# Joined operands in the down products, a narrow last norm and a reordered start in a kernel of two networks

## The chip, the cores and the metric

The kernel runs on one core of a Trainium2 chip. The metric is device time in microseconds (us) of one execution; the lower the better. A profiled execution gives times of each instruction on TensorE (PE), VectorE (DVE), ScalarE (ACT), GpSimd (POOL) and the DMA queues; SyncE (SP) only issues DMAs here.

## The reference

Two networks in a row, on 256 tokens of width 1024, all in float32.

```
x = first_block(x, meta_tokens, ...)     # h = rmsnorm([16 meta tokens, x]); proj = h @ w_in; split in
                                         # u_pool, z_pool, q, k, v, z_attn, f_logit (8 columns), g_pool, g_attn
                                         # pooled linear map, forgetting attention, gates, w_out, rmsnorm
return second_block(x, mem, ...)

# second_block, two layers of this form, ffn1 and ffn2 in each, so four FFNs (a1, a2, b1, b2):
x = x + 0.5 * swiglu(rms_norm(x, g1), w_gu, w_down)   # w_gu 1024 x 5632, w_down 2816 x 1024
x = x + mixer(rms_norm(x, g)) @ w_out                 # gated delta net (a) or latent attention (b), and memory attention
x = x + 0.5 * swiglu(rms_norm(x, g2), w_gu, w_down)
return rms_norm(x, final_norm)

def swiglu(x, w_gu, w_down):
    gate, up = split(x @ w_gu, 2)
    return (silu(gate) * up) @ w_down
```

## The kernel before, in words

Activations lie feature by token: `x[:, m, :]` is a tile of 128 features by 256 tokens, eight tiles. A product in nearly full float32 is made from rounded parts: every weight block w is split into `w_hi` (ACT, line 534) and `w_lo` = w - `w_hi` (DVE, line 1012), every activation likewise, and the sum hi·hi + lo·hi + hi·lo is accumulated in PSUM. `triple` (lines 1900 to 1904) does this with three matmuls of 256 columns. `project_halves` (lines 1922 to 1933) does it with two: with the weight part `w_hi` it streams the activation's hi and lo parts side by side, 512 columns, into both halves of a PSUM bank (the joined operand), and with `w_lo` it streams the hi part alone into the lower half. Whoever reads the bank must add the halves: for the gate and up products, ACT copies the upper half (`take_low`), DVE adds the lower (line 1315) and multiplies by the norm's `rstd` (line 1317).

Weights come as a stream of slabs, two units each, into a ring of four raw slabs (SP queue). A unit is 8 blocks of 128 x 128, or 11 in the down products. There are four places for split units (`RING`). `slot(u)` on ACT splits `w_hi` of unit u+4 once unit u was used; `slot(u)` on DVE splits `w_lo` of unit u+3. PE waits for `lo_ready` of a unit, then multiplies. Results go in turn to four PSUM banks `main[t % 4]`; `bank_of(t)` waits until the result four tiles back was taken (`evac`). All engines run fixed programs in written order, joined by semaphores; no scheduler moves anything.

The stages that the change touches are these.

- The start: ACT and DVE make the hi and lo parts of the eight token tiles (`xg`, lines 552 and 1046), and between them the squares and their sum for the norm (lines 548 and 1041). PE makes the forget product of 8 columns with `wf` (into bank 0, which it begins only when the constants are there), then the norm's sum over features (line 1940), then units 0 to 39 of `w_in`, with the attention of the first network between them from unit 12 on.
- Unit 32 (`POOL_AT`): four pooled products with their own weights, into the main banks; DVE takes them at line 1174.
- An FFN: 44 gate and up tiles, then 8 down tiles of 22 blocks each, with `triple` on `h_hi`, `h_lo`. `residual` (DVE line 1289, ACT line 548 and 552) adds each down tile to x and makes the next stage's parts and squares at once; the next product begins with the tiles it has, and waits for the eighth last.
- The last FFN, b2: PE makes the first units before `rstd` of its norm is known; the results wait in the four banks.
- The end: squares of x are summed (`acc`), line 1940 sums them over features into 128 equal rows of 256, ACT takes the root (line 558), DVE the reciprocal (line 1051), DVE scales eight tiles (line 1759), and each goes out as one DMA of 128 KB (line 512).

## Time and profile before

| what | us |
|---|---|
| median of 3 runs | 1251.57 (1250.9 to 1253.28) |
| the profiled execution | 1253.48 |
| its span, first to last instruction | 1251.7 |
| PE busy | 1221.9 (98%) |
| DVE busy | 938.6 (75%) |
| ACT busy | 744.2 (59%) |
| DMA | 209.99 MB, mean 168 GB/s |
| mean granted TensorE clock | 0.991 of 2.4 GHz |

The table is read from the top: the engine with the largest share is the one whose pauses matter. A matmul's duration in the rows includes its way through the array and overlaps the next one; what a matmul costs in a full stretch is the distance between starts.

### The profile page before, as it was taken

How to read it: one execution, taken by the hardware profiler on the slowest of the kernel's cores; microseconds unless marked ns; L12 is line 12 of the kernel's file. 1: busy time of each engine (PE TensorE's matmuls, PEld its weight loads, DVE VectorE, ACT ScalarE, POOL GpSimd, SP SyncE). 2: the span in 40 equal slices, each digit the busy share in tenths (PEclk: the TensorE clock that was granted, in tenths of full speed). 3: DMA queues.
4: the chain of work that ended last, by engine and by line, in shares of the span. 5: the costliest groups of instructions: out<-in, count | busy, mean ns of one | idle time of the engine just before them, and what ended most of it. 6: DMA issues, size and time to landing. Idle time of an engine off the chain costs nothing.

```text
span 1251.7 us, 23696 instructions
## 1 busy us (share of the span) xinstructions
PE 1221.9 (98%) x8600; PEld 1138.7 (91%) x8600; DVE 938.6 (75%) x1602; ACT 744.2 (59%) x1199; POOL 97.6 (8%) x106
## 2 busy tenths in 40 slices
PE   7999999999999998999999999999999999999996
PEld 6899999988899998989888899988899988788996
DVE  7576789988865888567888866888875777888853
ACT  7454556777754677456777645666654556666531
POOL 7261000000000014400000000000000010000000
PEclk9999999999999999998999999999999999999999
DMA  8534645555664444113455643555663423455721
GB/s 340 183 136 144 203 168 174 205 193 182 232 223 140 138 161 152 35 35 135 170 200 180 252 173 110 198 196 188 210 227 126 160 87 116 169 199 179 264 96 34
DMA packets 48983, 209.99 MB, mean 168 GB/s; under 512 B 3446, under 2 KB 6020, under 8 KB 44436
## 3 DMA queue, kind: packets, MB, share of 16 engines
q1 hardware_dynamic: 47424, 204.42, 46.6%
q10 hardware_dynamic: 1492, 4.68, 1.0%
q8 instruction: 42, 0.69, 0.2%
q14 instruction: 25, 0.20, 0.0%
HBM read 207.99 MB, written 1.10 MB: 167 GB/s over the span
## 4 chain that ended last, share of the span: by engine, by line
PE 92%; DVE 5%; DMA 1%; issue 1%; ACT 1%; DVEq 0%; ACTq 0%
PE main L1929 25%; PE main L1902 15%; PE main L1904 15%; PE main L1903 15%; PE main L1931 13%; DVE w_lo L1012 1%; PE side L2009 1%; DVE cy L1418 1%; PE main L2343 1%; PE side L1983 1%; PE main L2218 1%; PE side L2218 1%; PE main L2525 1%; PE main L2529 1%; PE main L2527 1%
## 5 line engine op out<-in xcount | busy, mean ns | idle before, releaser
L1929 PE MATMUL main<-xg,w_hi 128*128 128x512 f32 x1376 | 483.5, 394 | 3.0 <-DVE w_lo L1012 2.5
L1012 DVE TENSOR_TENSOR w_lo<-raw,w_hi 128x1024 fp32r<-128x1024 f32 (+2 forms) x364 | 468.7, 1296 | 7.1 <-ACT w_hi L534 6.1
L534 ACT ACTIVATE w_hi<-raw 128x1024 fp32r<-128x1024 f32 (+2 forms) x364 | 402.8, 1109 | 105.7 <-PE main L1904 100.0
L1931 PE MATMUL main<-xg,w_lo 128*128 128x256 f32 x1376 | 386.6, 281 | 0.0
L1929 PEld LDWEIGHTS main<-xg,w_hi 128*128 128x128 f32 x1376 | 259.0, 188 | 63.0 <-DVE w_lo L1012 2.8
L1931 PEld LDWEIGHTS main<-xg,w_lo 128*128 128x128 f32 x1376 | 259.4, 188 | 0.1
L1902 PE MATMUL main<-h_hi,w_hi 128*128 128x256 f32 x704 | 198.5, 282 | 0.1
L1903 PE MATMUL main<-h_hi,w_lo 128*128 128x256 f32 x704 | 198.1, 281 | 0.0
L1904 PE MATMUL main<-h_lo,w_hi 128*128 128x256 f32 x704 | 198.1, 281 | 0.0
L1902 PE MATMUL main<-xg,w_hi 128*128 128x256 f32 (+1 forms) x624 | 181.2, 290 | 1.5 <-DVE y L1174 0.9
L1903 PE MATMUL main<-xg,w_lo 128*128 128x256 f32 (+1 forms) x624 | 176.5, 283 | 0.0
L1904 PE MATMUL main<-xg,w_hi 128*128 128x256 f32 (+1 forms) x624 | 176.4, 283 | 0.0
L1902 PEld LDWEIGHTS main<-h_hi,w_hi 128*128 128x128 f32 x704 | 132.5, 188 | 1.1 <-issue 0.9
L1904 PEld LDWEIGHTS main<-h_lo,w_hi 128*128 128x128 f32 x704 | 132.5, 188 | 0.0
L1903 PEld LDWEIGHTS main<-h_hi,w_lo 128*128 128x128 f32 x704 | 132.5, 188 | 0.0
L1902 PEld LDWEIGHTS main<-xg,w_hi 128*128 128x128 f32 x624 | 118.5, 190 | 2.8 <-DVE y L1174 1.1
L1904 PEld LDWEIGHTS main<-xg,w_hi 128*128 128x128 f32 x624 | 118.6, 190 | 0.0
L1903 PEld LDWEIGHTS main<-xg,w_lo 128*128 128x128 f32 x624 | 118.2, 189 | 0.4
L552 ACT ACTIVATE xg<-x,par 128x256 fp32r<-128x256 f32 (+2 forms) x56 | 28.0, 509 | 101.1 <-DVE x L1289 90.3
L1289 DVE SCALAR_TENSOR_TENSOR x<-main,x 128x256 f32 (+1 forms) x40 | 17.0, 425 | 88.6 <-PE main L1904 88.6
L1315 DVE TENSOR_TENSOR hid<-main,hid 128x256 f32<-128x256 f32 x86 | 36.5, 424 | 50.8 <-ACT hid L723 50.6
L737 ACT ACTIVATE h_hi<-hid 128x256 f32 (+1 forms) x86 | 36.0, 419 | 55.2 <-DVE hid L1332 55.2
(435 smaller groups left out, 1696.0 us busy)
## 6 DMA issues: line engine op xcount, KB each, us to landing
raw<-in_w_gu_a SPq DMA_DIRECT2D x44, 1024.0 KB, 5.2
raw<-in_w_gu_b SPq DMA_DIRECT2D x44, 1024.0 KB, 5.2
raw<-in_w_down_a SPq DMA_DIRECT2D x16, 1408.0 KB, 6.0
raw<-in_w_down_b SPq DMA_DIRECT2D x16, 1408.0 KB, 6.0
raw<-in_w_in SPq DMA_DIRECT2D x16, 1024.0 KB, 5.4
raw<-in_w_in_a SPq DMA_DIRECT2D x13, 1024.0 KB, 5.2
raw<-in_w_gates SPq DMA_DIRECT2D x4, 1024.0 KB, 5.2
raw<-in_w_up SPq DMA_DIRECT2D x4, 1024.0 KB, 5.2
```

What stands on the lines that cost most here:

```text
L534: act.activation(w_hi[:, u % RING, 0:n], raw[:, s % RAW, u % 2, 0:n], ACT.Copy).then_inc(hi_ready, 1)
L552: act.activation(dst, src, ACT.Copy, scale=g).then_inc(xh_ready, 1)
L737: act.activation(h_hi[:, row, :], hid[:, t % 2, :], ACT.Copy).then_inc(h_hi_ready, 1)
L1012: return dve.tensor_tensor(dst, src, hi.bitcast(F32), ALU.subtract)
L1289: dve.scalar_tensor_tensor(xm, main[(t + m) % 4][:, 0:SEQ], alpha, xm, ALU.mult, ALU.add).then_inc(evac, 1)
L1315: dve.tensor_tensor(dst, main[(t0 + n) % 4][:, 0:SEQ], dst, ALU.add).then_inc(evac, 1)
L1902: pe.matmul(dst, a_hi, b_hi, start=first, stop=False)
L1903: pe.matmul(dst, a_lo, b_hi, start=False, stop=False)
L1904: return pe.matmul(dst, a_hi, b_lo, start=False, stop=last)
L1929: pe.matmul(bank[:, :], piece(w_hi, u, k), xg[:, :, k, 0:SEQ], start=k == 0, stop=k == KC - 1, skip_group_check=True)
L1931: ins = pe.matmul(bank[:, 0:SEQ], piece(w_lo, u, k), xs_hi[:, k], start=False, stop=k == KC - 1, skip_group_check=True)
L2218: ins = pe.matmul(dst[:, i * P:(i + 1) * P], lhs(i), rhs(i), start=first, stop=True, skip_group_check=not first)
```

## The change

It has seven parts. (1) The down products of all four FFNs use the joined form: `h_both` holds `h_hi` and `h_lo` in one tensor, each block is one matmul of 512 columns and one of 256, and DVE's `residual` has two instructions, one for each half of the bank. (2) In b2 the first four gate and up tiles use `triple` again (`joined_halves`), so that DVE takes them with one instruction each and ACT copies nothing. (3) The start: the token tiles are split without squares between; squares (`sq_in`) and their sum come later, between the first weight splits; the root's table is loaded at the very start by a dummy; the forget weights lie in `par`; the forget product goes to side bank 2 and does not wait for the constants; unit 0's weights come as two DMAs and are split in halves; ACT and DVE split six and six units ahead of the loop; two constant DMAs move to SP's queue behind the first four slabs. (4) The pooled products go to side banks 0 and 1. (5) At unit 12 the maxima of the first head come ahead of a weight split; ACT's sine moves from unit 7 to 10. (6) The last norm sums into 2 columns (token on partition), ACT's root and DVE's reciprocal work on 128 x 2, and two matmuls spread the result over features. The gain is multiplied into `scaled` by ACT during the down products. (7) The output goes out in three DMAs of 4, 2 and 2 tiles, behind three multiplications.

```diff
-            ("forget", 1), ("in1", 31), ("pool", 4), ("gates", 8), ...
+            ("forget", 1), ("in1", 31), ("gates", 8), ...
+STORES = (slice(0, 4), slice(4, 6), slice(6, 8))
-        h_hi, at = place("h_hi", free0, [P, FT, SEQ], F32R)
-        h_lo, at = place("h_lo", at, [P, FT, SEQ], F32R)
+        h_both, at = place("h_both", free0, [P, 2, FT, SEQ], F32R)
+        h_hi, h_lo = h_both[:, 0], h_both[:, 1]
+        def joined_halves(which, t, i=0):
+            return which != "b2" or t >= 2 or not isinstance(i, int)
+        def pool_tile(g):
+            return side[g // 2][:, g % 2 * SEQ:(g % 2 + 1) * SEQ]
@@ SP
-            for j in range(RAW):
+            sp.dma_start(raw[:, 0, 0, 0:KC * P], dram["w_in1"][0][:, 0, :]).then_inc(first_in, 16)
+            sp.dma_start(raw[:, 0, 1, 0:KC * P], dram["w_in1"][0][:, 1, :]).then_inc(landed[0], 16)
+            for j in range(1, RAW):
                 load(j)
+            sp.dma_start(pos[:, :], dram["pos"]).then_inc(pos_in, 16)
+            sp.dma_start(const[:, K_ROT:], dram["const"][:, K_ROT:]).then_inc(mask_in, 16)
...
-            for m in range(KC):
-                sp.wait_ge(out_ready, m + 1)
-                sp.dma_start(out[m], x[:, m, :]).then_inc(stored, 16)
+            for j, rows in enumerate(STORES):
+                sp.wait_ge(out_ready, j + 1)
+                sp.dma_start(out[rows].rearrange("m p n -> p m n"), scaled[:, rows, :]).then_inc(stored, 16)
@@ ACT, the start
+            act.activation(root[:, 0:1], one_c, ACT.Sqrt, bias=eps_c)
             for k in range(KC):
-                square_free(k)
                 scale_hi(xg_hi[:, k, :], x0[:, k, :], gain("in1", k))
-                square(x0[:, k, :], TOK, k)
...
+            for i in range(2):
+                half = slice(i * KC * P // 2, (i + 1) * KC * P // 2)
+                act.activation(w_hi[:, 0, half], raw[:, 0, 0, half], ACT.Copy).then_inc((half_hi, hi_ready)[i], 1)
+            for u in range(1, RING + 2):
+                if u < 3:
+                    rows = slice((u - 1) * KC // 2, u * KC // 2)
+                    act.activation(sq_in[:, rows, :], x0[:, rows, :], ACT.Square).then_inc(sq_ready, u)
                 split_hi(u)
+            root_of("in1", TOK)
@@ DVE, residual
+                if halves is not None:
+                    dve.scalar_tensor_tensor(xm, bank[:, SEQ:2 * SEQ], alpha, xm, ALU.mult, ALU.add)\
+                       .then_inc(half_added, 1)
+                    dve.wait_ge(half_added, KC * halves + m + 1 + off)
+                dve.scalar_tensor_tensor(xm, bank[:, 0:SEQ], alpha, xm, ALU.mult, ALU.add).then_inc(evac, 1)
@@ DVE, first tiles of b2 (the same for hid)
-                    both_halves(gate_n[:, t % 2, :], 2 * t, i)
+                    if joins:
+                        both_halves(gate_n[:, t % 2, :], 2 * t, i)
+                    else:
+                        taken(gate_n[:, t % 2, :], t0 + 2 * t, rstd[:, 0:SEQ]).then_inc(evac, 1)
@@ DVE, the end
+            dve.reciprocal(rstd[:, 0:2], root[:, 0:2]).then_inc(rstd_ready, 1)
+            dve.tensor_scalar(spread_r[:, 0, :], ident, rstd[:, 0:1], None, ALU.mult).then_inc(spread_ready, 1)
+            for rows in STORES:
+                dve.tensor_tensor(scaled[:, rows, :], scaled[:, rows, :],
+                                  side[2][:, 0:SEQ].unsqueeze(1).to_broadcast([P, n, SEQ]), ALU.mult).then_inc(out_ready, 1)
@@ PE
-            pe.wait_ge(const_in, 16)
-            bank = bank_of(0)
+            bank = side[2]
...
-            norm_sum("in1", TOK)
+                    if u == 2:
+                        pe.wait_ge(const_in, 16)
+                        norm_sum("in1", TOK)
...
-                                ins = triple(bank[:, 0:SEQ], piece(w_hi, u, b), piece(w_lo, u, b),
-                                             h_hi[:, k, :], h_lo[:, k, :], k == 0, k == FT - 1)
+                                pe.matmul(bank[:, :], piece(w_hi, u, b), h_both[:, :, k, :], start=k == 0,
+                                          stop=k == FT - 1, skip_group_check=True)
+                                ins = pe.matmul(bank[:, 0:SEQ], piece(w_lo, u, b), h_hi[:, k, :], start=False,
+                                                stop=k == FT - 1, skip_group_check=True)
```

On PE, at the end of a down tile's loop and of the program (`h_hi`, `h_lo`, `h_both` are the FFN's hidden tiles), the rows before are these.

```order
L1902 MATMUL main<-h_hi,w_hi 128x256
L1903 MATMUL main<-h_hi,w_lo 128x256
L1904 MATMUL main<-h_lo,w_hi 128x256
L2179 REGISTER_ALU
L2179 COMPARE_AND_BRANCH
L1940 MATMUL side<-acc,const 128x256
```

And in the changed kernel:

```order
L2269 MATMUL main<-h_both,w_hi 128x512
L2271 MATMUL main<-h_both,w_lo 128x256
L2260 REGISTER_ALU
L2260 COMPARE_AND_BRANCH
L2686 MATMUL side<-const,acc 128x1 x2
L2690 MATMUL side<-const,sq 128x1 x2
L2695 MATMUL side<-spread_r,const 128x128 x2
```

Three matmuls for a block became two, and the one sum of the norm became three pairs of narrow matmuls.

On DVE, at the first tiles of b2, from the reciprocal of its norm on (`gate_n` and `hid` are the gate and the up result), before:

```order
L1051 RECIPROCAL rstd<-root 128x256
L1315 TENSOR_TENSOR gate_n<-main,gate_n 128x256
L1317 TENSOR_TENSOR gate_n<-gate_n,rstd 128x256
L1315 TENSOR_TENSOR hid<-main,hid 128x256
L1317 TENSOR_TENSOR hid<-hid,rstd 128x256
L1332 TENSOR_TENSOR hid<-hid,gate_s 128x256
L1012 TENSOR_TENSOR h_lo<-hid,h_hi 128x256
L1315 TENSOR_TENSOR gate_n<-main,gate_n 128x256
L1317 TENSOR_TENSOR gate_n<-gate_n,rstd 128x256
L1012 TENSOR_TENSOR w_lo<-raw,w_hi 128x1024
```

And in the changed kernel:

```order
L1086 RECIPROCAL rstd<-root 128x256
L1175 TENSOR_TENSOR gate_n<-main,rstd 128x256
L1175 TENSOR_TENSOR hid<-main,rstd 128x256
L1395 TENSOR_TENSOR hid<-hid,gate_s 128x256
L1047 TENSOR_TENSOR h_both<-hid,h_both 128x256
L1175 TENSOR_TENSOR gate_n<-main,rstd 128x256
L1047 TENSOR_TENSOR w_lo<-raw,w_hi 128x1024
```

Three instructions fewer stand between the reciprocal and the weight split.

On DVE at the start (`sq_in` holds all squares, `w_lo` the low part of a unit), the changed kernel has:

```order
L1081 SCALAR_TENSOR_TENSOR xg<-x_97,par,xg 128x272 x7
L1047 TENSOR_TENSOR w_lo<-raw,w_hi 128x512 x2
L1047 TENSOR_TENSOR w_lo<-raw,w_hi 128x1024
L1158 TENSOR_TENSOR sq_in<-sq_in 128x1088
L1047 TENSOR_TENSOR w_lo<-raw,w_hi 128x1024
L1161 TENSOR_TENSOR sq_in<-sq_in 128x544
L1163 TENSOR_TENSOR acc<-sq_in 128x272
L1047 TENSOR_TENSOR w_lo<-raw,w_hi 128x1024 x3
L1086 RECIPROCAL rstd<-root 128x272
```

Before, each of the eight `xg` rows had a row `L1041 TENSOR_TENSOR acc<-acc,sq 128x272` behind it, two splits followed, and then the reciprocal; the sums now lie among six splits.

## Rows read from the trace of the kernel before

**Rows 1.** The page: busy time by engine, and the chain that ended last.
```profile
PE 1221.9 (98%) x8600; PEld 1138.7 (91%) x8600; DVE 938.6 (75%) x1602; ACT 744.2 (59%) x1199; POOL 97.6 (8%) x106
PE 92%; DVE 5%; DMA 1%; issue 1%; ACT 1%; DVEq 0%; ACTq 0%
```

**Rows 2.** Timeline (start us, duration us, engine, line, op): gate and down of a1.
```profile
225.94 0.40 PE L1929 MATMUL main<-xg,w_hi 128*128 128x512 f32 x1
...
349.29 0.28 PE L1902 MATMUL main<-h_hi,w_hi 128*128 128x256 f32 x1
...
412.23 0.28 PE L1902 MATMUL main<-xg,w_hi 128*128 128x256 f32 x1
```

**Rows 3.** Timeline where a down stage ends: a1, a2, b1.
```profile
412.56 0.42 DVE L1289 SCALAR_TENSOR_TENSOR x<-main,x 128x256 f32 x1 [2.48 <-PE main L1904]
414.01 0.48 DVE L1046 SCALAR_TENSOR_TENSOR xg<-x,par,xg  x1 [1.03 <-ACT xg L552]
414.71 0.28 PE L1902 MATMUL main<-xg,w_hi 128*128 128x256 f32 x1
...
778.28 0.39 PE L1902 MATMUL main<-xk_hi,w_hi 128*128 128x256 f32 x1
...
982.13 0.48 DVE L1046 SCALAR_TENSOR_TENSOR xg<-x,par,xg  x1 [1.11 <-ACT xg L552]
```

**Rows 4.** Timeline of the start.
```profile
4.71 1.28 ACT L552 ACT_TABLE_LOAD   x1 [4.71 <-DMA x<-in_x]
6.01 0.52 ACT L552 ACTIVATE xg<-x,par 128x272 fp32r<-128x272 f32 x1
7.09 0.43 DVE L1041 TENSOR_TENSOR acc<-acc,sq 128x272 f32<-128x272 f32 x1
8.08 0.60 PE L1902 MATMUL main<-xg,wf_hi 128*128 128x272 f32 x1 [8.08 <-DMA const<-in_const]
8.47 0.43 PE L1903 MATMUL main<-xg,wf_lo 128*128 128x272 f32 x1
13.94 0.39 PE L1903 MATMUL main<-xg,wf_lo 128*128 128x272 f32 x1
15.23 0.38 PE L1902 MATMUL main<-xg,w_hi 128*128 128x256 f32 x1 [0.33 <-DVE w_lo L1012]
```

**Rows 5.** Timeline at units 12 and 13.
```profile
60.70 0.97 PE L1963 MATMUL side<-k,qz 128*128 128x144 f32 x4 [0.78 <-DVE small L1084]
64.60 0.55 PE L1983 MATMUL side<-const,s 128*128 128x128 f32 x3
```

**Rows 6.** Timeline at the pooled products.
```profile
132.04 0.28 PE L1904 MATMUL main<-pool_lo,w_hi 128*128 128x256 f32 x1
133.18 0.38 PE L1902 MATMUL main<-xg,w_hi 128*128 128x256 f32 x1 [0.87 <-DVE y L1174]
```

**Rows 7.** Timeline of the first tiles of b2.
```profile
1061.31 0.42 DVE L1315 TENSOR_TENSOR gate_n<-main,gate_n 128x256 f32<-128x256 f32 x1
1066.12 1.22 DVE L1012 TENSOR_TENSOR w_lo<-raw,w_hi 128x1024 fp32r<-128x1024 f32 x1
1067.40 0.50 PE L1929 MATMUL main<-xg,w_hi 128*128 128x512 f32 x1 [2.49 <-DVE w_lo L1012]
1068.91 0.63 PE L1929 MATMUL main<-xg,w_hi 128*128 128x512 f32 x1
1072.11 0.47 PE L1929 MATMUL main<-xg,w_hi 128*128 128x512 f32 x1
```

**Rows 8.** The end: timeline, and the output DMAs' time to landing.
```profile
1241.12 0.42 DVE L1289 SCALAR_TENSOR_TENSOR x<-main,x 128x256 f32<-128x256 f32 x1 [6.50 <-PE main L1904]
1245.60 3.26 DVE L1759 SCALAR_TENSOR_TENSOR x<-x,par,rstd 128x256 f32<-128x256 f32 x8
...
DMA to landing us min/median/max: 1.7/1.8/1.9
```

**Rows 9.** Windows on PE: stretch, busy (count), granted clock, DMA share, GB/s.
```profile
560.00:570.00 10.00, 10.00 (x46) 0.51 0.01 2
```

More of the change, by code:

```diff
@@ L756, in ffn @@
                 else:
+                    act.activation(root[:, 0:1], one_c, ACT.Sqrt, bias=eps_c)
                     for m in range(KC):
@@ L996, in _ @@
             ffn("b2")
-            root_of("end2", SEQ)
+            act.wait_ge(ss_ready, NORM["end2"] + 1)
+            act.activation(root[:, 0:2], side[3][:, 0:2], ACT.Sqrt, bias=eps_c, scale=1.0 / D).then_inc(root_ready, 1)
+            act.wait_ge(rstd_ready, NORM["end2"] + 1)
+            act.activation(spread_r[:, 1, :], ident, ACT.Copy, scale=rstd[:, 1:2]).then_inc(spread_ready, 1)
         @block.vector
@@ L1350, in ffn, with down @@
                 u0, t0 = first_unit("w_down_" + which), FIRST_TILE["down_" + which]
-                def down(m, i=0):
+                def down(m, i=0, summed=True):
                     slot(u0 + 2 * m, i * 8)
                     unit_done(u0 + 2 * m + 1, i * 8)
-                    residual(m, t0, then, 0.5, i, 4)
+                    residual(m, t0, then, 0.5, i, 4, halves=f, summed=summed)
                     slot(u0 + 2 * m + 1, i * 8)
@@ L2067, in _ @@
                     for j in range(2):
[L2068 removed]
                         unit_begin(first_unit("w_pool") + j)
[L2070 removed]
+                        for i in range(2):
                             g = 2 * j + i
[L2072 removed]
+                            ins = triple(pool_tile(g), piece(w_hi, first_unit("w_pool") + j, i),
                                          piece(w_lo, first_unit("w_pool") + j, i),
@@ L2169, in turn @@
                     for j in range(4):
-                        project_halves(u0 + j, bank_of(t0 + j, i * 4), i * 4, first if j == 0 else None)
+                        if which == "b2" and first is not None:
+                            project(u0 + j, bank_of(t0 + j)[:, 0:SEQ], xs_hi, xs_lo, 0, first if j == 0 else None)
+                        else:
+                            project_halves(u0 + j, bank_of(t0 + j, i * 4), i * 4, first if j == 0 else None)
                         if first is not None and j == (2 if which == "b2" else 0):
@@ L2599, in _ @@
             ffn("b2")
-            norm_sum("end2")
+            c = SQ0["end2"] + KC - 1
+            pe.wait_ge(acc_done, c)
+            for t in range(2):
+                pe.matmul(side[3][:, t:t + 1], acc[:, t * P:(t + 1) * P], ones[:, 0:1], start=t == 0, stop=False,
+                          skip_group_check=True)
+            pe.wait_ge(sq_ready, c + 1)
+            for t in range(2):
+                ins = pe.matmul(side[3][:, t:t + 1], sq[:, c % 2, t * P:(t + 1) * P], ones[:, 0:1], start=False,
+                                stop=True, skip_group_check=True)
+            ins.then_inc(ss_ready, 1)
+            pe.wait_ge(spread_ready, 2)
+            for t in range(2):
+                ins = pe.matmul(side[2][:, t * P:(t + 1) * P], ones, spread_r[:, t, :], start=True, stop=True)
+            ins.then_inc(rows_ready, 1)
 def _units(units):
```

154 lines of the change are left out of this document (95 added, 59 removed).

## The prediction

> **What bounds the kernel.** I read the page's busy times first. PE is busy 1221.9 of 1251.7 us and the chain that ended last is PE for 92% [rows 1]; DVE's 75% and ACT's 59% are cover. So time can come from two places only: from the distance between the starts of matmuls in full stretches, and from the 30 us in which PE stands. The timeline says where it stands. It does not begin before 8.08 us (and then waits for the constants), and is ready for the first large product at 15.23 [rows 4]; it pauses for 0.87 us at the pooled products [rows 6], for 2.49 us in b2 [rows 7], and after the last down product for the 10.6 us from 1241.12 to the span's end at 1251.7 [rows 8]. The reader should check each part of the change against this list. PE's duration column does not serve here: a matmul of 256 columns is shown with 0.28 us and of 512 with 0.39 or 0.40, which would make a triple 0.84 and a pair 0.68 and promise 704 x 0.16 = 113 us. They overlap; only starts count.
>
> **Down products.** Both forms stand in one FFN. The 44 gate and up tiles of a1 are 352 joined pairs between 225.94 and 349.29, 123.35 us, less about 0.35 for the norm's sum among them: 0.3494 us a pair. The 8 down tiles are 176 triples from 349.29 to 412.23, 62.94 us: 0.3576 each, of which about 0.28 us in all is pauses at loop turns that stay (my estimate from a start that comes 0.2 us late once a turn), so 0.356 [rows 2]. The difference is 0.0066 us a block, and the four FFNs have 4 x 176 = 704 blocks: 4.6 us. From below: were the pauses of the loop to go as well, 704 x 0.0082 = 5.8 us; from above, nothing, if the joined form is no faster in this stage. Weights split by ACT and DVE do not bind: DVE waited 2.48 us for PE at the last tile [rows 3], and gets one more instruction of 0.42 us per tile of 7.8 us.
>
> That per-matmul overhead is also a subject of the Trainium skill. Its page "TensorE: Matmul & The Clock Gate", section "Wait — 56ns, not 53.3ns?", says that a warm matmul costs its columns at 2.4 GHz and about 2.5 ns. By this rule a joined pair would save one such 2.5 ns, 1.8 us over 704 blocks in place of 4.6. The rows do not agree with it in size: a third of 0.356 is 119 ns where the rule gives 109. I go by the rows.
>
> **What the second residual instruction costs.** After a down stage the next product needs the eighth tile of `xg` for its last block. In a1 the residual starts at 412.56 and the low part is ready at 414.01 + 0.48 = 414.49; PE wants it at 414.71, so 0.22 us are free. The second instruction with its wait takes 0.46 (0.42 and a semaphore's 0.04). PE then waits 0.24 and loses some more at restart: 0.3. In a2 PE already is late (778.28 where eight steps of 0.356 would have put it some 0.2 earlier), so all 0.46 is added. In b1 the operand is there at 982.61, PE wants it at about 982.74: 0.4. Together 1.15 us lost [rows 3]. Bounds: 0 if the slack is larger than I read it, 4 x 0.5 = 2 us.
>
> **The start.** Before, the table load of 1.28 us begins only when the tokens land at 4.71, the first hi part is made at 6.01, and DVE gives 0.50 + 0.43 us to each tile because of the sum; PE waits until 8.08 for the constants and runs the 24 forget matmuls at 0.227 us from start to start, the half clock level (1.2 GHz), until about 13.9, where the first duration under 0.43 stands; then comes the norm's sum and a wait for `w_lo`, and unit 0 at 15.23 [rows 4]. After: the table is loaded while the tokens travel, hi parts run from 4.71, one each 0.46 us, the forget weights are split by 6.1, and PE starts at 6.2. The tiles come at 0.5 us, PE at the half level takes 3 x 0.227 = 0.68, so PE is its own limit: 6.2 + 8 x 0.68 = 11.65. By then unit 0's half is there: ACT ends its tiles at 8.8 and the half split at 9.3, DVE at about 10.0. So unit 0 begins at 11.65, 3.6 us earlier. Back go 0.35 for the norm's sum, which now lies ahead of unit 2 (its inputs: two squares of 1088 columns on ACT, 1.1 us each, three additions on DVE among the splits, ready at 16.8 where PE wants them at 17.4) and 0.2 because PE still has the half level for its first blocks, if it rises some 5.9 us after PE's first matmul as before. Net 3.0 us. Next in line is `rstd`: ACT's root waits for unit 1 to be used (17.4) and one split, the reciprocal ends at 21.8, the first result is taken at 22.6, and PE needs its bank for unit 4 at 23.5; the split of unit 7 is done at 31.8 and wanted at 33.2. Both have over 0.9 us to spare, so I cost them at nothing; without that cover they cost what they miss. The DMAs moved to SP's queue stand behind four slabs and nobody needs them before POOL's bias tiles. Bounds: 1 us (weights land late, or `rstd` holds a bank) to 5 us (PE gets the full level 3 us sooner, which brings 1.5).
>
> **Unit 12.** PE waits 0.78 us for the maxima [rows 5]. The moved split lets them come 1.2 us sooner, but DVE's own work up to the normalised scores that PE wants at 64.60 is the same in sum, and PE will wait there: nothing, up to 0.8 at best. The sine's move is covered by ACT's idle time.
>
> **Pooled products.** Their banks no longer hold the next one: from 132.04 + 0.12 to 133.18, 1.0 us [rows 6]. What comes next is `w_lo` of the following unit, ready before it is wanted.
>
> **First tiles of b2.** 32 blocks go back to triples: 32 x 0.0066 = 0.2 lost, and `rstd` comes 0.14 later. From the gate's start at 1061.31 to the split at 1066.12 lie 4.81 us. After: start at 1061.45, gate 0.45, hid 0.45, product 0.45, ACT's hi part and DVE's lo part 0.95 with the semaphores, gate 0.45: the split begins at 1064.2, and PE resumes at 1065.45, not at 1067.40: 1.95 us. PE would have been free at 1064.8, so its pause shrinks from about 2.65 to 0.65. After the long pause the granted clock fell: pairs of 0.64 us from 1068.91 to 1072.11, five of them where 0.35 is normal, with the edges 1.6 us [rows 7]. A pause of 0.87 us at 133.18 brought no such fall [rows 6], so I count the 1.6 as gone. Together 3.6 - 0.2 = 3.4 us; bounds 1.7 (the clock falls all the same) and 4.
>
> **The end.** Before: 4.48 us from the residual to the first scaling, 3.26 for the eight, and 2.84 to the end of the span, most of it the last store's 1.8 [rows 8]. After, from the residual's start: 0.88 for two halves, 0.46 square, 0.4 for narrow sums, 0.3 root, 0.2 reciprocal, 0.4 spreading factors, 0.5 for two matmuls, so 3.2; then 1.15 + 0.65 + 0.65 for the three multiplications (1.22 us for 1024 columns stands in rows 7; I take the same rate from PSUM): 5.65. The last store has 256 KB behind 768 KB, 2.2 to landing, and 0.4 to the end: 8.25 where it was 10.6. 2.3 us gained; bounds 0.5 (each small instruction 0.2 dearer, stores that queue) and 3.5.
>
> **Sum.** 4.6 - 1.15 + 3.0 + 1.0 + 3.4 + 2.3 = 13.15 us. The profiled execution took 1253.48 (span 1251.7), 1.9 above the median of the runs. Less 13.15 it would be 1240.3 (span 1238.5); the median 1251.57 becomes 1238.4.
>
> **Rivals.**
> (a) The joined form brings nothing in the down stage: 1238.4 + 4.6 = 1243.0. For it: the pair is faster by 2% only, and the two halves of `h_both` lie farther apart than those of `xg`. Against it: the same instruction forms run at 0.3494 in all of 352 blocks [rows 2]. By the skill's 2.5 ns, in a sentence of its own: 1241.2.
> (b) The start gives back what it gains, `rstd` or a late slab holding PE at unit 4: gain 0 there, 1241.4. For it: ACT's root now stands behind two splits that wait for PE. Against: 0.9 us of slack.
> (c) The half clock level moves. At 560 to 570 PE ran at 0.51 although busy all the time [rows 9]; ten such us cost 5. A shift of the program by some us could make that stretch shorter or longer, or put one at another place: 1238.4 with 2.5 more or less. Against a large effect: the three runs differ by 2.4 us only.
> (d) Slower: the 512-column read over `h_both` takes longer for each block. The sum turns negative when a pair costs more than 0.3494 + (13.15 + 2.5) / 704 = 0.372 us with the margin counted; at 0.375 the kernel takes 1238.4 + 704 x 0.0256 = 1256.4. The pairs of gate and up show no such cost with halves that also lie apart, so 2 in 100.
> (e) It does not do what it says: an instruction order that leaves b2's pause at 2.5 us and the clock's fall: 1238.4 + 3.6 = 1242.0. The order of rows shows three instructions less there, so this is little likely.
>
> **How the numbers follow.** Forecast with its own spread (1236 to 1241): 0.62. (a) 0.09, (b) 0.09, (c) beyond that spread 0.10, (e) 0.05, (d) 0.02, and 0.03 for others. The range takes in (a), (b), (e), the better half of (c), and the bounds of start and end: 1233 to 1244. A change of 0.2%, 2.5 us, is what a measurement of this kernel can tell from none. All cases but (d) and the others end under 1249: faster 0.95, same 0.02, slower 0.03.
>
> **What would show it.** Down tiles at 7.69 us (22 x 0.3494) where they were 7.83; unit 0 at 11 to 12 us; no pause behind the pooled products; in b2 a pause under 1 us and no pairs of 0.64 us after it; some 8.3 us from the last residual to the end; pauses of 0.3 to 0.5 us where the three down stages end. It would be wrong if pairs in the down stage stand at 0.356 or more, if PE waits for a bank at unit 4, or if a stretch at the half level appears where there was none.

## The result, and the profile after

The changed kernel takes 1245.42 us (median of six runs, 1242.98 to 1246.03), the kernel before in the same comparison 1253.15 (1250.9 to 1255.7). The ratio is 0.9937, 95% interval 0.9925 to 0.9948: 7.7 us or 0.6% faster. Forecast were 1238.4 and a gain of 13.15, with a range of 1233 to 1244. The direction was right, the number and the range were wrong.

The profiled execution of the changed kernel took 1242.98 us (span 1241.2), 10.5 less than the profiled one of before (span 1251.7), and is at the same time the fastest of its six. So the miss has two parts to keep apart: what the terms of the sum bring in these two traces (13.15 forecast, 10.5 found), and how far one trace stands for the median (10.5 found, 7.7 in the medians).

The page first, busy time by engine and the chain that ended last, for [rows 1]:

```profile
PE 1216.3 (98%) x7938; PEld 1105.3 (89%) x7938; DVE 945.4 (76%) x1622; ACT 744.6 (60%) x1200; POOL 99.8 (8%) x106
PE 89%; DVE 8%; ACT 1%; issue 1%; DMA 1%; DVEq 0%; ACTq 0%
```

There are 662 matmuls fewer, but busy PE fell by 5.6 us only: this column can't price a matmul form, but the distances of starts can. Timeline of the start, and of the down stage of a1 (start us, duration us, engine, line, op), for [rows 4] and [rows 2]:

```profile
4.89 0.52 ACT L574 ACTIVATE xg<-x,par 128x272 fp32r<-128x272 f32 x1 [1.63 <-DMA par<-in_par]
6.38 0.60 PE L1971 MATMUL side<-xg,wf_hi 128*128 128x272 f32 x1 [6.38 <-DVE wf_lo L1047]
9.27 0.39 PE L1971 MATMUL side<-xg,wf_hi 128*128 128x272 f32 x1
10.88 0.28 PE L1971 MATMUL main<-xg,w_hi 128*128 128x256 f32 x1
...
344.96 0.40 PE L2269 MATMUL main<-h_both,w_hi 128*128 128x512 f32 x1
345.31 0.39 PE L2269 MATMUL main<-h_both,w_hi 128*128 128x512 f32 x1
...
407.10 0.28 PE L1971 MATMUL main<-xg,w_hi 128*128 128x256 f32 x1
```

PE begins at 6.38 where it was 8.08. At about 9.4 us it goes from the half level (1.2 GHz) to the full one. I read this from the rows, since the clock column has 1.00 for the windows from 0 to 20 us in both traces: up to there matmuls of 272 columns start 0.227 us apart and last 0.43, behind it they start 0.125 apart and last 0.29. Unit 0 starts at 10.88, not at 15.23. The down stage, from the first `h_both` row to the first `xg` row behind it, takes 62.14 us where it took 62.94. In this way I read the distance between the two traces at the start of each stage, before minus after:

| where | before | after | ahead by |
|---|---|---|---|
| unit 0 | 15.23 | 10.88 | 4.35 |
| pooled products begin | 130.64 | 126.62 | 4.02 |
| down a1 begins, ends | 349.29, 412.23 | 344.96, 407.10 | 4.33, 5.13 |
| down a2 begins, ends | 712.62, 775.56 | 707.81, 769.95 | 4.81, 5.61 |
| down b1 begins, ends | 917.33, 980.26 | 912.30, 974.44 | 5.03, 5.82 |
| down b2 begins, ends | 1177.98, 1240.92 | 1168.92, 1231.06 | 9.06, 9.86 |
| span ends | 1251.7 | 1241.2 | 10.5 |

(The end of b2's down stage is its last start plus 0.12.) Each down stage gains 0.80, and behind each of the first three about 0.5 goes back. The norm's sum, the next row common to both, stands 4.61, 5.01 and 5.36 ahead. The end of a1's down stage shows why, for [rows 3] (a bracket gives the idle time before and its releaser):

```profile
407.40 0.42 DVE L1338 SCALAR_TENSOR_TENSOR x<-main,x 128x256 f32 x1 [1.77 <-PE main L2271]
407.86 0.42 DVE L1341 SCALAR_TENSOR_TENSOR x<-main,x 128x256 f32 x1
409.47 0.49 DVE L1081 SCALAR_TENSOR_TENSOR xg<-x,par,xg  x1 [1.18 <-ACT xg L574]
410.01 0.38 PE L1971 MATMUL main<-xg,w_hi 128*128 128x256 f32 x1 [0.28 <-DVE xg L1081]
```

There are two residual instructions, 0.46 apart. The low part of `xg` is ready 2.86 us behind the stage's end (407.10) where it was 2.26, and now PE waits for it. The pooled products, for [rows 6], have lost one wait and got a smaller one at the next unit, and a second one stands at 210.15 (the trace of before has no wait there):

```profile
126.62 0.28 PE L1971 MATMUL side<-pool_hi,w_hi 128*128 128x256 f32 x1
127.16 1.21 DVE L1047 TENSOR_TENSOR w_lo<-raw,w_hi 128x1024 fp32r<-128x1024 f32 x1
127.92 0.28 PE L1973 MATMUL side<-pool_lo,w_hi 128*128 128x256 f32 x1
128.52 0.35 PE L1971 MATMUL main<-xg,w_hi 128*128 128x256 f32 x1 [0.32 <-DVE w_lo L1047]
...
210.15 0.36 PE L1971 MATMUL main<-mem_hi,w_hi 128*128 128x256 f32 x1 [0.30 <-DVE w_lo L1047]
```

First tiles of b2, for [rows 7]:

```profile
1056.05 0.42 DVE L1175 TENSOR_TENSOR gate_n<-main,rstd 128x256 f32<-128x256 f32 x1
1056.27 0.28 PE L1973 MATMUL main<-xg,w_hi 128*128 128x256 f32 x1
1056.60 0.49 PE L1998 MATMUL main<-xg,w_hi 128*128 128x512 f32 x1
1058.61 1.22 DVE L1047 TENSOR_TENSOR w_lo<-raw,w_hi 128x1024 fp32r<-128x1024 f32 x1
1059.88 0.50 PE L1998 MATMUL main<-xg,w_hi 128*128 128x512 f32 x1 [0.23 <-DVE w_lo L1047]
1060.33 0.39 PE L1998 MATMUL main<-xg,w_hi 128*128 128x512 f32 x1
```

The pause of 2.49 us is now 0.23, and no row of 0.63 follows; the granted clock is 1.00 in the windows from 1050 to 1080. The end, for [rows 8]:

```profile
1231.26 0.42 DVE L1338 SCALAR_TENSOR_TENSOR x<-main,x 128x256 f32<-128x256 f32 x1 [5.93 <-PE main L2271]
1232.18 0.42 ACT L570 ACTIVATE sq<-x 128x256 f32<-128x256 f32 x1 [6.91 <-DVE x L1341]
1232.65 0.61 PE L2690 MATMUL side<-const,sq 128*128 128x1 f32 x4 [1.08 <-ACT sq L570]
1233.29 0.26 ACT L1030 ACTIVATE root<-side,small 128x2 f32<-128x2 f32 x1 [0.30 <-PE side L2690]
1233.59 0.17 DVE L1821 RECIPROCAL rstd<-root 128x2 f32<-128x2 f32 x1 [1.44 <-ACT root L1030]
1233.79 0.40 ACT L1032 ACTIVATE spread_r<-const,rstd 128x128 f32<-128x128 f32 x1 [0.23 <-DVE rstd L1821]
1235.06 2.42 DVE L1828 TENSOR_TENSOR scaled<-scaled,side 128x1024 f32<-128x1024 f32 x3 [0.98 <-PE side L2695]
...
DMA to landing us min/median/max: 3.0/3.1/3.3
```

From the residual to the first scaling 3.80 us (before 4.48); from there to the end of the span 6.14 (before 6.10), because a store now takes 3.0 to 3.3 us to land where it took 1.7 to 1.9. In all it is 9.94 where it was 10.58 (the page gives the span's end to 0.1 us, so such differences hold to 0.05). Last come the windows on PE (stretch, busy (count), granted clock, DMA share, GB/s), for [rows 9]:

```profile
480.00:490.00 10.00, 9.22 (x66) 0.83 0.32 107
550.00:560.00 10.00, 9.40 (x56) 0.78 0.01 2
560.00:570.00 10.00, 9.79 (x60) 0.71 0.00 0
```

### The profile page after: what moved, and what is told of

Same layout as the page of the kernel before. It is cut to its first block, busy times and chain, and to the rows that moved or that the text cites. A ratio compares the mean times of both kernels' runs of the same rounds, so it can differ in the third digit from the quotient of the medians.

```text
span 1241.2 us, 22479 instructions
## 1 busy us (share of the span) xinstructions
PE 1216.3 (98%) x7938; PEld 1105.3 (89%) x7938; DVE 945.4 (76%) x1622; ACT 744.6 (60%) x1200; POOL 99.8 (8%) x106
## 4 chain that ended last, share of the span: by engine, by line
PE 89%; DVE 8%; ACT 1%; issue 1%; DMA 1%; DVEq 0%; ACTq 0%
PE main L1998 25%; PE main L2269 13%; PE main L2000 13%; PE main L1971 7%; PE main L1973 7%; PE main L2271 7%; PE main L1972 7%; DVE w_lo L1047 2%; DVE cy L1481 2%; PE side L2078 1%; PE main L2426 1%; PE side L2052 1%; PE main L2301 1%; PE side L2301 1%; PE main L2608 1%
## 5 line engine op out<-in xcount | busy, mean ns | idle before, releaser
L1047 DVE TENSOR_TENSOR w_lo<-raw,w_hi 128x1024 fp32r<-128x1024 f32 (+3 forms) x365 | 468.6, 1292 | 7.9 <-ACT w_hi L556 7.1
L1998 PE MATMUL main<-xg,w_hi 128*128 128x512 f32 x1344 | 470.2, 393 | 0.3 <-DVE w_lo L1047 0.2
L2269 PE MATMUL main<-h_both,w_hi 128*128 128x512 f32 x704 | 247.9, 394 | 0.4
L2271 PE MATMUL main<-h_both,w_lo 128*128 128x256 f32 x704 | 199.1, 283 | 0.0
L1971 PE MATMUL main<-xg,w_hi 128*128 128x256 f32 (+1 forms) x656 | 191.0, 291 | 1.3 <-DVE xg L1081 0.9
L1973 PE MATMUL main<-xg,w_hi 128*128 128x256 f32 (+1 forms) x656 | 185.5, 283 | 0.0
L2269 PEld LDWEIGHTS main<-h_both,w_hi 128*128 128x128 f32 x704 | 132.2, 188 | 32.0 <-DVE w_lo L1047 1.6
L2271 PEld LDWEIGHTS main<-h_both,w_lo 128*128 128x128 f32 x704 | 132.4, 188 | 0.0
L767 ACT ACTIVATE h_both<-hid 128x256 f32 (+1 forms) x86 | 36.0, 419 | 54.4 <-DVE hid L1395 54.4
L747 ACT ACTIVATE hid<-main 128x256 f32<-128x256 f32 x84 | 32.1, 382 | 56.4 <-PE main L2000 56.4
L1338 DVE SCALAR_TENSOR_TENSOR x<-main,x 128x256 f32 (+1 forms) x32 | 13.6, 425 | 67.5 <-PE main L2271 67.5
L1081 DVE SCALAR_TENSOR_TENSOR xg<-x,par,xg 128x256 fp32r<-128x256 f32 (+2 forms) x56 | 26.3, 486 | 32.3 <-ACT xg L574 32.3
```

The lines of the kernel that those rows point to most:

```text
L747: act.activation(dst, main[(t0 + n) % 4][:, SEQ:2 * SEQ], ACT.Copy).then_inc(low_half, 1)
L767: act.activation(h_hi[:, row, :], hid[:, t % 2, :], ACT.Copy).then_inc(h_hi_ready, 1)
L1047: return dve.tensor_tensor(dst, src, hi.bitcast(F32), ALU.subtract)
L1971: pe.matmul(dst, a_hi, b_hi, start=first, stop=False)
L1973: return pe.matmul(dst, a_hi, b_lo, start=False, stop=last)
L1998: pe.matmul(bank[:, :], piece(w_hi, u, k), xg[:, :, k, 0:SEQ], start=k == 0, stop=k == KC - 1, skip_group_check=True)
```

## The experiments

All runs change one thing of the changed kernel, if not said otherwise; e5 to e7 and e9 to e12 were executed once each. The diffs show the lines that matter, and `...` stands for the rest. "Ahead" and "behind" are offsets of the same matmul in two traces.

**e1: the changed kernel again.**

> The changed kernel unchanged, to see how its executions differ. Its six runs fell in two groups, 1243.0 to 1243.2 and 1245.2 to 1246.0, and the one profile is of the lower group. Theory A (the half clock level, 1.2 GHz, comes and goes with when it falls): the profile of this run, if it is of the upper group, shows 5 us more at the half level than the first profile (4 us after PE's first matmul in place of 3, or a longer stretch near 550 to 570, or pairs of 0.64 us in the last FFN), and no stage is longer where the clock is full. Theory B (a wait that differs): the stretches of half level are the same and a pause of 2 to 3 us stands somewhere else. Median again 1243 to 1246.

1245.3 us, ratio 0.9927 (0.9915 to 0.994). Its profiled execution took 1246.96, 4.0 more than the first, and its windows differ from those above:

```profile
480.00:490.00 10.00, 6.60 (x54) 1.00 0.31 107
550.00:560.00 10.00, 9.31 (x51) 0.76 0.14 57
560.00:570.00 10.00, 10.00 (x50) 0.56 0.00 0
```

The clock rises later at the start (unit 0 at 12.07, 1.19 behind). At 467.70 PE waits 0.9 us for a `w_lo`, which it did not in the first trace (2.0 behind), and between 470 and 588 us it falls back to 3.5 behind, where it stays. All down stages, the waits behind them and b2's pause are the same. So one and the same program differs by 3.5 us in three places, two of them with the clock. Neither theory holds alone: part is the half level (A), part a wait that differs (B). The first trace was a lucky one: with e10 the changed kernel was executed 13 times, four times at 1242.9 to 1243.5 us and nine times at 1244.6 to 1247.0.

**e2: down products unjoined, one residual instruction.**

```diff
-  pe.matmul(bank[:, :], piece(w_hi, u, b), h_both[:, :, k, :], ...)
-  ins = pe.matmul(bank[:, 0:SEQ], piece(w_lo, u, b), h_hi[:, k, :], ...)
+  ins = triple(bank[:, 0:SEQ], piece(w_hi, u, b), piece(w_lo, u, b), h_hi[:, k, :], h_lo[:, k, :], ...)
-  residual(m, t0, then, 0.5, i, 4, halves=f, summed=summed)
+  residual(m, t0, then, 0.5, i, 4, summed=summed)
```

> Only the joined form in the down products is undone: three matmuls of 256 columns a block and one residual instruction a tile; all else as changed. Theory A (my reading of the two traces): down stages at 0.356 us a block in place of 0.351, 62.9 us in place of 62.1, so 0.8 x 4 = 3.2 us back; the ends of the three inner down stages 1.4 us better in sum and the last 0.46: net 1.3 us slower than the changed kernel, span about 1242.5. Rival (the prediction's 4.6 and 1.15): 3.4 us slower or more. A second rival: the joined form in the down stage gives nothing in sum, within 0.5 us.

1247.15 us, ratio 0.9944 (0.993 to 0.9957): 1.85 slower than e1 by the medians (expected were 1.3), but the intervals overlap, so it is the stages in the trace that show the effect. In the trace two down stages take 62.94 us as before, and two take 63.61, with 7.92 us for each of their tiles where the others have 7.83. The ends are 0.44 to 0.46 us shorter. The joined form is thus worth 0.8 to 1.5 us a stage and costs some 0.45 at each end.

**e3: b2's first tiles joined again.**

```diff
   def joined_halves(which, t, i=0):
-      return which != "b2" or t >= 2 or not isinstance(i, int)
+      return True
   ...                       # and the count of halves and PE's loop to match
```

> Only part 2 is undone: the first four tiles of the last FFN are joined pairs again. Theory A (the prediction's step): the pause of some 2.5 us and the fall of the granted clock behind it (pairs of 0.64 us for some 3.3 us) come back, 3.4 to 3.7 us slower than the changed kernel. Rival: the clock does not fall, since all lies 6 us earlier, and only 1.7 to 2 us are lost.

1247.93 us, ratio 0.9947 (0.9933 to 0.9961), 2.6 slower than e1 by the medians, with intervals that overlap a little. Timeline of PE and its clock:

```profile
1063.49 0.50 PE L1997 MATMUL main<-xg,w_hi 128*128 128x512 f32 x1 [2.48 <-DVE w_lo L1046]
1064.57 0.63 PE L1997 MATMUL main<-xg,w_hi 128*128 128x512 f32 x1
...
1060.00:1070.00 10.00, 7.51 (x34) 0.83 0.37 112
```

The pause of 2.48 us and the half level are both back, and the trace loses 3.7 us against the first one between b1 and the down stage of b2. Part 2 alone explains that term.

**e4: the halves of `h_both` next to each other** (`[P, FT, 2, SEQ]`), and **e5: a row pitch of 264 floats.**

```diff
-  h_both, at = place("h_both", free0, [P, 2, FT, SEQ], F32R)
+  h_both, at = place("h_both", free0, [P, FT, 2, SEQ], F32R)        # e4
+  h_both, at = place("h_both", free0, [P, 2, FT, SEQ + 8], F32R)    # e5
   ...                       # and the matmul's operand to match
```

> The hi and lo half of each hidden tile lie side by side, so the 512 columns are one contiguous piece, and all else is as changed. Theory A (the distance of the two halves costs the 512-column read time; pairs stand at 0.3510 us in the down stage and at 0.3492 in gate and up, whose halves are 8.7 KB apart and not 22): the down stage's pairs go to 0.349 or less, 1.3 us in sum. Rival (something else in the stage, as the DVE's or ACT's wider weight splits, slows it): the pairs stay at 0.351 and the time stays.

> Changed kernel with one distance changed: the joined halves of h are held with a row pitch of 264 floats instead of 256 (the halves of a chunk and the chunks of a half no longer lie at multiples of 1024 bytes); the arithmetic is the same. Theory B1 (the joined pair in the down products takes 0.3510 us and not the 0.3492 of the gate and up products because of how its operand lies in SBUF): a block of a pair falls from 0.351 to 0.349, each down stage gets 176 x 0.0018 = 0.3 us shorter. Rival B2 (it is the write traffic of the weight splits or the walk over two weights, not the layout): 0.351 stays and nothing moves.

e4: 1244.51 us, ratio 0.9922 (0.9908 to 0.9937), and 7.72 us a tile in all four stages, as in the changed kernel. e5 (one execution, 1246.42): 7.75 in all four. So theory A of e4 and B1 of e5 are refuted, and B2 is half right, since the time did not fall but did move. Neither distance is why a pair stands at 0.3510 here and at 0.3492 in the gate and up products; the odd pitch makes it worse by 0.03 a tile. What the 0.0018 us are stays open.

**e6: the wide last norm, with the three stores kept.**

```diff
-  act.activation(root[:, 0:2], side[3][:, 0:2], ACT.Sqrt, ...)     # and the two spreading steps
+  root_of("end2", SEQ)
-  side[2][:, 0:SEQ].unsqueeze(1).to_broadcast([P, n, SEQ]), ALU.mult)
+  rstd[:, 0:SEQ].unsqueeze(1).to_broadcast([P, n, SEQ]), ALU.mult)
```

> Changed kernel with part 6 alone undone: the last norm is again over rows of 256, its sum by one matmul of all eight tiles, root and reciprocal over 256 columns; joined operands and the three stores stay. Theory D1 (the narrow chain is shorter, by less than I forecast: 3.80 us from the last residual instruction to the first scaling where the wide one takes 4.5 plus what the second residual instruction adds): last matmul to end of span 10.14 + 0.7 to 1.1 = 10.9 to 11.2 us. Rival D2 (the narrow norm gives nothing, its two short matmul steps and two more handovers eat what the short root saves): 10.0 to 10.3 us. My prediction's own size (2.3 us in all) would make it 12.1 or more.

One execution, 1246.72 us.

```profile
1233.92 0.43 DVE L1335 SCALAR_TENSOR_TENSOR x<-main,x 128x256 f32<-128x256 f32 x1 [5.93 <-PE main L2264]
1235.29 0.42 DVE L1073 TENSOR_TENSOR acc<-acc,sq 128x256 f32<-128x256 f32 x1 [0.48 <-ACT sq L570]
1235.76 0.70 PE L2002 MATMUL side<-acc,const 128*128 128x256 f32 x2 [1.88 <-DVE acc L1073]
1237.01 1.75 DVE L1083 RECIPROCAL rstd<-root 128x256 f32<-128x256 f32 x1 [1.30 <-ACT root L580]
1238.80 2.43 DVE L1821 TENSOR_TENSOR scaled<-scaled,rstd 128x1024 f32<-128x1024 f32 x3
```

The chain to the first scaling is 4.88 us, that of the narrow norm 3.80 in the first trace: 1.08 for the narrow norm, as D1 said. From residual to the end of the span it is 11.0 (narrow: 9.94). In e1, e4 and e5 the granted clock fell before or at the start of the four spreading matmuls, which took 1.15, 1.22 and 1.23 us, not 0.71; there the narrow chain is 4.2 to 4.3 and only 0.6 is left of the gain.

**e7: eight stores of one tile.**

```diff
-STORES = (slice(0, 4), slice(4, 6), slice(6, 8))
+STORES = tuple(slice(m, m + 1) for m in range(8))
```

> Changed kernel with its three stores at the end as eight of one tile each (128 KB). Theory E1 (the changed kernel's end is set by bytes: three stores of 256 to 512 KB within 1.3 us land 3.1 us after issue where those of before landed 1.8): with one tile each the first starts after 0.3 us of scaling instead of 0.9 and the last lands about 2 us after its issue; end 0.3 to 0.8 us earlier, last matmul to end of span 9.4 to 9.9 us. Rival E2 (the eight issues of SyncE, about 0.45 us apart with their waits, become the bound): first issue at 0.4, last at 0.4 + 7 x 0.45 = 3.6 us, landing 1.8 behind it: 5.4 us from first scaling to the end where it is 5.8 now; no change within 0.4.

One execution, 1243.16 us.

```profile
1235.38 2.73 DVE L1828 TENSOR_TENSOR scaled<-scaled,side 128x256 f32<-128x256 f32 x8 [1.19 <-PE side L2695]
1235.83 3.78 SPq L534 DMA_DIRECT2D out<-scaled  x8
...
DMA to landing us min/median/max: 1.7/1.8/1.9
```

Each store lands in 1.8 us again, but SyncE needs 3.78 for eight of them. From the first scaling to the end it is 6.0 us, with three stores 6.14, as E2 said. With eight small stores the issues are the limit. With large ones I take it to be the bytes, which no run tried alone: from the first issue to the span's end the three stores take 4.89 us and the four of e8, for the same 1 MB, 4.88.

**e8: the last tile of each half unjoined, four stores of two tiles.**

```diff
   for k in range(FT):
+      if m == 3:
+          ins = triple(bank[:, 0:SEQ], piece(w_hi, u, b), piece(w_lo, u, b), h_hi[:, k, :], h_lo[:, k, :], ...)
+          continue
   ...                       # and the count of the wait between the two residual instructions
-  residual(m, t0, then, 0.5, i, 4, halves=f, summed=summed)
+  residual(m, t0, then, 0.5, i, 4, halves=None if m % 4 == 3 else f, summed=summed)
-STORES = (slice(0, 4), slice(4, 6), slice(6, 8))
+STORES = (slice(0, 2), slice(2, 4), slice(4, 6), slice(6, 8))
```

(in the tile loop of the down products m counts the four tiles of a half)

> Changed kernel with two edits: in each half of four tiles of the down products the last tile (m = 3 and m = 7) is computed unjoined, so that its residual needs one instruction, and the output leaves in four stores of two tiles. Theory: the joined form costs 0.46 us at each end of a down stage where the second residual instruction stands on the path to the norm, and gives only 22 x 0.005 = 0.11 us for the tile. Ends 4 x 0.46 = -1.8, tiles 8 x 0.11 = +0.9, stores -0.3: about 1.2 us faster than the changed kernel, 1244.1 by its median of 1245.3. Rival (the end of a down stage waits for the split of x, not for the second residual instruction): only the 0.9 us of the tiles show, 1246.

1241.24 us (four runs, 1239.59 to 1242.71), ratio 0.9899 (0.9882 to 0.9915): the fastest version, 3.5 us under the changed kernel by the ratios, with intervals that just touch. Against the first trace of the changed kernel, each down stage loses 0.2 to 0.3 us, each of three ends gives back 0.4 to 0.5, and from the last down product to the end 0.9 go (one residual instruction less, and a first store 0.5 us earlier behind the first scaling); 1.2 in sum, as expected. The trace is 3.4 faster: 1.3 more are gone at 560 us (clock) and 1.1 at 996 us. The latter is a wait that the traces of before, of the changed kernel and of e1, e3 to e7 and e9 to e12 have; only e2 and e8 have not. The changed kernel there (POOL is GpSimd):

```profile
996.32 2.24 DVE L1129 TENSOR_SCALAR s_b<-s_b,small 128x256 f32<-128x256 f32 x2
996.60 1.81 POOL L1954 TENSOR_TENSOR q_rope<-q_rope,cos 128x768 f32<-128x768 f32 x1 [6.21 <-PE main L2535]
```

and e8:

```profile
994.56 0.61 DVE L1129 TENSOR_SCALAR s_b<-s_b,small 128x256 f32<-128x256 f32 x2
994.88 1.98 POOL L1954 TENSOR_TENSOR q_rope<-q_rope,cos 128x768 f32<-128x768 f32 x1 [6.24 <-PE main L2539]
```

Two scalings that take 0.61 us take 2.24 where POOL's instruction begins 0.28 behind the first of them, and not where it begins 0.32 behind. All of it is in the second scaling, 1.97 us for 0.35, which then ends 0.15 behind POOL's. By its recorded start it is ahead of POOL's in every trace: by 0.01 to 0.02 us in the 12 traces that have the wait, by 0.05 in e2 and e8. PE waits 1.1 us for it. No run took the POOL instruction away, so that it is the cause is read from these 14 traces and not tried.

**e9 to e11: before, the changed kernel and e8 once more, unchanged.**

> The kernel before, unchanged, a second profiled execution. Theory F1 (the start and the half clock level near 480 to 570 us vary from execution to execution by up to 1.2 and by some 3 us of time in the kernel before as in the changed one, so that one profile of each can't tell the gain to better than about 3 us): unit 0 at 15.2 to 16.4 us, time at the half level between 470 and 580 anywhere from 7 to 20 us, the rest of the offsets equal within 0.2. Rival F2 (the kernel before is steady and only the changed kernel varies): unit 0 at 15.2 and the window from 560 to 570 at 0.51 as in the first profile, all offsets within 0.3.

> The changed kernel, unchanged, a third profiled execution. By F1: unit 0 between 10.8 and 12.1 us, 7 to 20 us at the half level between 470 and 580; down stages 62.14 us, waits of 1.1 for s_b and 0.7 for xk_lo as in the first two. Rival: the first profile (10.88 us, 1242.98) is the typical one and its repetition the odd one.

> The version with the last tile of each half unjoined and four stores, unchanged, a second profiled execution. It was 3.5 us faster than the changed kernel by its ratio where the two edits were expected to bring 1.2. Theory G1: 1.1 us more come from a wait of PE for s_b near 998 us, which a scaling instruction of DVE beside a POOL instruction causes and which this version slips past; it is gone in every execution of this version, and the rest is the half clock level, which varies. Rival G2: the wait is chance and comes back here, and between 470 and 580 the half level takes 7 us again because it is this version's property.

e9 took 1256.19 us: unit 0 at 15.35, 2.1 behind the first trace of before at 589 us, and 0.67 more in the down stage of b1, whose tiles have 7.92 us here. e10 took 1242.93: unit 0 at 11.10, 0.1 to 0.2 ahead of the first trace from 584 us on. e11 took 1243.49: unit 0 at 12.22, the `s_b` wait of 1.1 us is back, 3.5 behind e8 at b2's down stage, and its spreading matmuls took 1.22 us, so that its end is 0.5 shorter than the changed kernel's and not 0.9. So the kernel before varies too (F1, though the 0.67 us of b1's stage are more than it allowed), and what e8's trace has beyond 1.2 us is chance: G2 was right on the wait, G1 on the clock, since 7 us at the half level became 13.6. That does not settle the medians. All five executions of this version took 1239.59 to 1243.49 us, median 1242.0, where the 13 of the changed kernel have 1245.2; of these 3.2 us, 2 stay unexplained. Added up over the windows between 470 and 580 us, (1 - granted clock) x 20 gives the time at the half level:

| trace | before | e9 | after | e1 | e10 | e6 | e8 | e11 |
|---|---|---|---|---|---|---|---|---|
| us | 13.8 | 20.6 | 13.6 | 13.6 | 6.8 | 20.4 | 7.0 | 13.6 |

The other traces have 10.2 (e2, e4, e5), 13.6 (e3, e12) and 13.8 (e7). This sum alone does not give the time: e1 has the same as the first trace and loses 1.5 us in the stretch, and e10 has half of it and gains 1.8 up to 558.6 us but waits 1.2 for `cat_lo_a` at 560.32. What counts is which instructions the low clock hits. How the loss divides between the clock and these waits was not tried.

**e12: the squares between the token splits.**

```diff
   scale_hi(xg_hi[:, k, :], x0[:, k, :], gain("in1", k))
+  if k % 4 == 3:
+      rows = slice(k - 3, k + 1)
+      act.activation(sq_in[:, rows, :], x0[:, rows, :], ACT.Square).then_inc(sq_ready, (k + 1) // 4)
...
-  if u < 3: ... act.activation(sq_in[:, rows, :], x0[:, rows, :], ACT.Square).then_inc(sq_ready, u)
```

> Changed kernel with one order of part 3 undone: ACT makes the square of each half of the tokens directly behind the splits of that half, not behind the splits of the first weights; everything else of the new start stays. Theory H1 (the start is PE's own time at the half clock level, the squares are only cover): ACT ends the tokens at 9.7 in place of 8.6 and the first half of w_hi at 11.2, w_lo follows at 11.9; PE starts as before at 6.4 and starts unit 0 at 11.9 to 12.2, whether the clock rises early (10.9 in the changed kernel) or late (12.1 to 12.2). So 0 to 1.1 us lost, far from the 3.2 to 4.4 that the whole part gained; the rest is the earlier first matmul (6.4 for 8.1) and tokens that come every 0.42 us where they came every 0.93. Rival H2 (the order of the squares is what the gain hangs on): unit 0 at 13.5 or later.

```profile
6.41 0.60 PE L1971 MATMUL side<-xg,wf_hi 128*128 128x272 f32 x1 [6.41 <-DVE wf_lo L1047]
10.48 1.14 ACT L622 ACTIVATE w_hi<-raw 128x512 fp32r<-128x512 f32 x2
11.88 0.38 PE L1971 MATMUL main<-xg,w_hi 128*128 128x256 f32 x1 [0.42 <-DVE w_lo L1047]
```

Unit 0 at 11.88 us, and 1.0 behind the first trace to the end (1243.98 in all): H1. Of the 3.2 to 4.4 us that the start gained, at most 1.0 hang on where the squares stand. The other changes of the start were not undone one by one.

## Why the prediction was wrong, by its own steps

| term | forecast | in the two traces | tested by |
|---|---|---|---|
| down products | 4.6 | 3.2 (4 x 0.80) | e2, e4, e5 |
| second residual, three ends | -1.15 | -1.6 (0.52, 0.60, 0.46) | e2, e8 |
| start | 3.0 | 4.0; with e1's start 2.8 | e1, e9, e12 |
| unit 12 | 0 | 0 | only read |
| pooled products | 1.0 | 0.3 | only read |
| first tiles of b2 | 3.4 | 3.7 | e3 |
| the end | 2.3 | 0.6 | e6, e7 |
| sum | 13.15 | 10.2 (10.5 with 0.3 in small shifts) | |

The steps that failed are, by size, the landing of the last stores and the chain to the first scaling at the end (1.7 us), the rate of a pair in the down stage (1.4 with the pause at the first tile), and the next `w_lo` that was to be ready behind the pooled products (0.7). These terms alone would not have left the range: 1251.57 less the measured 10.5 is 1241.1. What took the median out of it, by 1.4 us, is one step more, that a group of three executions and one trace were taken to stand for a kernel (see "The median").

**Down products.** The step "0.3494 us a pair" took the rate of the gate and up stage for the down stage. There a pair takes 0.3510, a triple 0.3560: 0.0050 a block where I had 0.0066, so 3.5 us for 704 blocks. The pauses at the first tile, which I let both forms share, are a little longer (8.06 to 8.07 us, against 7.72 plus 0.28), which leaves 3.2. Rival (a), no gain, and (d), a slower pair, are refuted by the stage times of e2. The Trainium skill's page "TensorE: Matmul & The Clock Gate", section "Wait — 56ns, not 53.3ns?", has some 2.5 ns for each warm matmul besides its columns; worked out from that figure, an estimate, one matmul less in each of 704 blocks would bring 1.8 us. Measured were 5.0 ns a block. That lies between 2.5 and my 6.6, and my reading of the rows was nearer.

**Second residual instruction.** Right in kind, somewhat too small. Without that instruction the three ends are shorter by 0.44, 0.46 and 0.46 us (e2), so the whole 0.46 arrived, also in a1, where I had taken 0.22 of slack off. The rest, 0.09 in a1 and 0.14 in a2, is in e2 as well: the operand comes that much later in the changed kernel whatever the residual has (in a1 0.60 us later and not 0.46). Why is open.

**Start.** Its mechanism held: the forget weights are ready at 6.33 us (forecast 6.1), PE starts at 6.38, and its own half level is its limit. The value depends on when the clock rises: at 9.4 us in the first trace, 9.8 in e10 or about 12.3 in e1, which puts unit 0 at 10.88, 11.10 or 12.07 (10.81 to 12.22 in all eleven traces with this start). The forecast let it rise late, so the 1.0 us above it is luck; with e1's rise the term is 2.8. Rival (b), a bank or a slab that holds PE at unit 4, did not come: between unit 0 and the pooled products PE waits once, 1.0 us at the scores of unit 13. The kernel before is less touched by it: in e9 the clock rose at 12.4 and not at 13.9, and unit 0 stood at 15.35 all the same, because there PE waited for the tokens' splits.

**Unit 12.** As forecast. The maxima no longer hold PE (it is 4.8 us ahead there, where it was 4.0), and the scores that follow give it back (4.07 ahead at 60.53, before 64.60).

**Pooled products.** The failed sentence is "`w_lo` of the following unit, ready before it is wanted". Its split begins at 127.16, behind an evacuation by DVE at 126.82, and ends at 128.37; PE was free at 128.04. The bank wait of 0.87 us had hidden it. So 0.64 was gained here, and another 0.3 of it went at 210.15, where PE waits 0.30 for a `w_lo`.

**First tiles of b2.** Right in size and cause, the clock included. Resuming was forecast at 1065.45 in the time of before, and it came at 1059.88 in a trace that was 5.4 ahead, so at 1065.2. Rival (e), a pause that stays, is refuted.

**The end.** This is the largest failed step. Of 1.7 us missing, 0.6 lie in the chain: forecast 3.2, found 3.80 (narrow sums 0.64 for 0.4, two spreading matmuls with their handover 0.82 for 0.5). The other 1.1 lie in "2.2 to landing, and 0.4 to the end": the rows of before had stores of 128 KB spread over 3.3 us; the three of the changed kernel, 1 MB issued in 2.0 us, land at 3.0 to 3.3. The multiplications (2.42 for 2.45) were right. The lower bound was 0.5, for "stores that queue", and that is where it ended.

**The median.** Here the sum was set against 1251.57 us, the median of three runs; later groups gave 1253.15, 1254.14 and 1254.2. The changed kernel's two groups of six gave 1245.42 and 1245.3, while its two good traces are at 1242.98 and 1242.93. Of the 7.0 us between 1238.4 and 1245.42, 1.6 are the base, 2.65 the terms, and about 2.8 that the trace of the changed kernel was 2.4 better than its own median, while that of before was 0.3 worse. Rival (c) came true beside the terms, with the waits that go with it: some 3 us from one execution to the next. I had it as a different case with a chance of 0.10; it belonged into every case as a spread.

## What to carry to other kernels

A rate read in one stage (0.3494 us a pair) need not hold in the next with the same instructions, and a short wait that is removed shows the next one behind it: ask what became ready when, to 0.1 us. Fewer and larger output stores move the cost from issue to bytes: count from the first issue to the last byte, not with the landing of a small store. And one trace of such a kernel stands for its median only to about 3 us in 1245, so that much belongs into the range before any term is argued.

## What the runs showed that was not expected

- The triples have two rates. Tiles of a down stage take 7.83 us, or 7.92 throughout the stage, in 3 of the 12 stages of triples that were profiled (before, e9, e2), at a granted clock of 1.00 in both; e9 shows it in the kernel before. All 36 stages of joined pairs in nine traces (the changed kernel, e1, e3 to e7, e10, e12) stay at 7.71 to 7.73 a tile, or 7.74 to 7.76 with the odd pitch. In e8 and e11, whose stages mix both forms, six of 16 tiles of triples took 7.92 and the others 7.83, and both kinds stand in one stage, so the rate is not always that of a whole stage. The joined form is thus also steadier, which one trace of before could not tell. The cause of the two rates is open.
- A store's landing by size, in the same place: 1.8 us for 128 KB (before, e7), 2.5 for 256 KB (e8), 3.0 to 3.3 for 512 and 256 KB (changed kernel). The time from first scaling to the end is 6.1, 6.0, 5.6 and 6.14 us in the kernel before, e7, e8 and the changed kernel; four stores were the best, because their first one is issued 0.72 us behind the first scaling and not 1.25.
- A few hundredths of a microsecond decide over 1.1: DVE's second scaling takes 0.35 us where its recorded start is 0.05 us ahead of a POOL instruction's (two traces), and 1.97 where it is 0.01 to 0.02 ahead (12 traces).
